# Half of k of two output chunks as seven half-size products, between the plain tiles of a decoder block's output stage

### What is the reference?

```python
h = rmsnorm(x, g_norm)
qa, ka, va, ga, qb, kb, vb, gb, fl, ma, mb = split(h @ w_in)
oa = rmsnorm(diff_attention(qa, ka, va), g_subln) * silu(ga)
ob = forgetting_attention(qb, kb, vb, log_f) * silu(gb)
m = sigmoid(ma) * (oa @ w_proj_a) + sigmoid(mb) * (ob @ w_proj_b)   # 256 x 2048
y = x + m @ w_out                                                    # 2048 x 2048 weights
out = rmsnorm(y, g_final)
```

### What does the change do?

The output chunks now run in the order 2, 0, 1 and then the last one. For chunks 0 and 1 the first half of k (eight k tiles) is taken as one 2 x 2 block product (two token blocks by two column chunks, over two halves of those k tiles) with seven products in place of eight. Each product is two short jobs of 6 matmuls, so 14 short jobs stand between 16 plain ones, and 30 jobs are where 24 were. The sums of blocks of `m` that the products need are formed by VectorE during the last two projection chunks (`m_sum`), from full-precision copies that ScalarE makes (`m32`), and split like the weights (`msum_hi_part`, `msum_lo_part`). The sums of weight blocks are formed by `add`, as in the merge gates, for four of the seven products. Two products are folded into the outputs by VectorE (`fold` with `near_residual`), three go straight into the accumulators of the plain tiles.

```diff
-JOBS = OUT_JOB + 32
+LAST_JOB = OUT_JOB + 30
+JOBS = LAST_JOB + TILES
...
+OUT_PLAIN = [(2, j) for j in range(TILES)] + [(0, j) for j in range(4, TILES)] + [(1, j) for j in range(4, TILES)]
+SUMS_BEHIND = [0, 0, 2, 1, 1, 1, 1, 1, 1, 1, 1, 1, 1, 1, 1, 0]
+OUT_ORDER = [kind for tile, sums in zip(OUT_PLAIN, SUMS_BEHIND) for kind in [tile] + ["s"] * sums]
+OUT_OF = {OUT_JOB + u: kind for u, kind in enumerate(OUT_ORDER) if kind != "s"}
+OUT_PLACE = {2: 0, 0: 1, 1: 2}
+SUM_JOB = ([MIXED_JOB + 16 * c + u for c in range(N_HEADS - 3) for u in SUM_STEPS] + [FOX_JOB + u for u in FOX_SUM_STEPS]
+           + [OUT_JOB + u for u, kind in enumerate(OUT_ORDER) if kind == "s"])
...
+MERGE_SUMS = GROUPS * FORMS * QUARTERS
+OUT_FORMS = (P1, P5, P6, P7, P4, P2, P3)
+OUT_TARGET = {P4: (1, 0), P2: (0, 0), P3: (0, 1)}
...
+        m32 = x_sb[:, 0:2 * 1024].rearrange("p (k n) -> p k n", k=TILES)
+        m_near, m_far = slice(0, 4), slice(4, TILES)
+        msums_raw = [y_sb[:, f // 2, (2 + f % 2) * CHUNK:(3 + f % 2) * CHUNK].rearrange("p (k n) -> p k n", k=4) for f in range(4)]
+        msum_hi = oT_hi[:, 0:HEADS, :].rearrange("p h n -> p (h n)").rearrange("p (f k n) -> p f k n", f=4, k=4)
...
+                    if g == GROUPS:
+                        n, half = {P1: (0, 0), P5: (1, 0), P6: (1, 1), P3: (1, 1), P7: (0, 0), P4: (0, 1), P2: (0, 1)}[f]
+                        return w_main[8 * (OUT + n) + 2 * half + q - 4]
...
+                        elif g == GROUPS:
+                            sp.wait_ge(msums_ready, 4)
...
-            for n in range(3):
-                banks_free(25 + n)
-                for j in range(TILES):
-                    if n == 0:
+            for job in range(OUT_JOB, LAST_JOB):
+                if job in OUT_OF:
+                    n, j = OUT_OF[job]
+                    first = 0 if n == 2 else 4
+                    if j == first:
+                        banks_free(25 + OUT_PLACE[n])
+                    if n == 2:
                         pe.wait_ge(mT_lo_ready, j + 1)
-                    tile(OUT_JOB + 8 * n + j, 1 - n % 2, hT_hi, hT_lo, 2 * j, 2, CHUNK, j == 0, j == TILES - 1)
-                    if n == 0 and j == 1:
+                    tile(job, 1 - OUT_PLACE[n] % 2, hT_hi, hT_lo, 2 * j, 2, CHUNK, j == first,
+                         j == TILES - 1, open_tok0=n == 0)
+                    if job == OUT_JOB + 1:
                         merged_transposes(3)
+                else:
+                    sum_tile(SUM_OF[job])
...
+                if n < 2:
+                    for b in range(2):
+                        act.activation(m32[:, 4 * n + 2 * b:4 * n + 2 * b + 2, :], (A, B)[b][:].rearrange("p (a n) -> p a n", a=2),
+                                       ACT.Copy, scale=0.5).then_inc(m32_ready, 1)
...
+            def msum_hi_part(i):
+                act.wait_ge(msums_ready, i + 1)
+                act.activation(msum_hi[:, i], msums_raw[i], ACT.Copy).then_inc(msums_hi_ready, 1)
...
+                    if n == 3:
+                        msum_hi_part(j)
...
+            def near_residual(m, n):
+
+                sl = slice(n * CHUNK, (n + 1) * CHUNK)
+                y_block = y_sb[:, m, sl] if (m, n) != (0, 1) else y_sb[:, 1, CHUNK:2 * CHUNK]
+                near_step[m, n] = counted(dve.tensor_tensor(y_sb[:, m, sl], y_block, x_res[:, m, sl], ALU.add))
...
+                if g == GROUPS:
+                    if f == P6:
+                        dve.wait_ge(kept, 2 * g + 2)
+                        dve.tensor_tensor(out_21, acc, out_11, ALU.add).then_inc(folded, 1)
+                        near_residual(0, 0)
+                        dve.wait_ge(folded, 5 * g + 1)
+                        chained(dve.tensor_tensor(out_22, out_21, out_12, ALU.add))
+                        near_residual(0, 1)
+                    if f == P7:
+                        dve.wait_ge(dve_step, near_step[0, 1])
+                        dve.tensor_tensor(out_22, acc, out_22, ALU.add)
+                        dve.tensor_tensor(out_21, acc, out_21, ALU.add).then_inc(folded, 1)
+                        dve.wait_ge(folded, 5 * g + 2)
+                        near_residual(1, 0)
+                        near_residual(1, 1)
+                    return
...
+            def m_sum(i):
+
+                if i == 0:
+                    dve.wait_ge(m32_ready, 4)
+                a, b, op = ((m32[:, m_near, tok1], m32[:, m_far, tok1], ALU.add),
+                            (msums_raw[0], m32[:, m_near, tok0], ALU.subtract),
+                            (m32[:, m_far, tok0], msums_raw[1], ALU.subtract),
+                            (m32[:, m_near, tok0], m32[:, m_near, tok1], ALU.subtract))[i]
+                if i in (1, 2):
+                    dve.wait_ge(msums_ready, i)
+                dve.tensor_tensor(msums_raw[i], a, b, op).then_inc(msums_ready, 1)
+
+            def msum_lo_part(i):
+                dve.wait_ge(msums_hi_ready, i + 1)
+                dve.tensor_tensor(msum_lo[:, i], msums_raw[i], msum_hi[:, i].bitcast(fp32), ALU.subtract).then_inc(msums_lo_ready, 1)
...
+                    if n == 2 and j == 3:
+                        m_sum(0)
+                        m_sum(1)
+                    if n == 3 and j == 0:
+                        m_sum(2)
+                        m_sum(3)
+                    if n == 3 and j >= 1:
+                        msum_lo_part(j - 1)
                 diff_gate(n)
...
+            for job in range(OUT_JOB, LAST_JOB):
+                if form_ended(job) is not None and form_ended(job)[1] not in (P1, P5):
+                    fold(*form_ended(job))
+                if job + 5 in SUM_OF and sum_parts(SUM_OF[job + 5])[1] in (P5, P6, P7, P4):
+                    add(SUM_OF[job + 5])
+                if job == OUT_JOB:
+                    msum_lo_part(3)
+                if job == OUT_JOB + 2:
+                    merged_lo(3)
+                t = job + RING
+                if t < LAST_JOB:
+                    split(t)
+                else:
+                    j = t - LAST_JOB
+                    dve.wait_ge(hi_ready, t + 1)
+                    dve.tensor_tensor(last_lo[:, (j + 2) % 4], raw_slot(t).rearrange("p (k n) -> p k n", k=2),
+                                      last_hi[:, (j + 2) % 4].bitcast(fp32), ALU.subtract).then_inc(lo_ready, 1)
+                if job in OUT_OF and OUT_OF[job] in ((2, TILES - 1), (1, 5), (1, TILES - 1)):
+                    residuals({(2, TILES - 1): 2, (1, 5): 0, (1, TILES - 1): 1}[OUT_OF[job]])
```

More of the change, by code:

```diff
@@ L42 @@
 OUT_JOB = DIFF_JOB + 16
-JOBS = OUT_JOB + 32
+LAST_JOB = OUT_JOB + 30
+JOBS = LAST_JOB + TILES
 HEAD_STEPS, SUM_STEPS = (0, 2, 4, 6, 8, 10, 12, 13), (1, 3, 5, 7, 9, 11, 14, 15)
 FOX_STEPS, FOX_SUM_STEPS = (0, 2, 4, 5, 8, 11, 14, 15), (1, 3, 6, 7, 9, 10, 12, 13)
-SUM_JOB = ([MIXED_JOB + 16 * c + u for c in range(N_HEADS - 3) for u in SUM_STEPS] + [FOX_JOB + u for u in FOX_SUM_STEPS])
+OUT_PLAIN = [(2, j) for j in range(TILES)] + [(0, j) for j in range(4, TILES)] + [(1, j) for j in range(4, TILES)]
[5 more added lines that the diff above has]
+           + [OUT_JOB + u for u, kind in enumerate(OUT_ORDER) if kind == "s"])
 SUM_OF = {job: s for s, job in enumerate(SUM_JOB)}
@@ L84, with quarters, last_sum_job, form_ended @@
 DIFF_OF = {diff_job(n, j): (n, j) for n in range(4) for j in range(4)}
+MERGE_SUMS = GROUPS * FORMS * QUARTERS
+OUT_FORMS = (P1, P5, P6, P7, P4, P2, P3)
+OUT_TARGET = {P4: (1, 0), P2: (0, 0), P3: (0, 1)}
 def sum_parts(s):
+    if s >= MERGE_SUMS:
+        return GROUPS, OUT_FORMS[(s - MERGE_SUMS) // 2], (s - MERGE_SUMS) % 2
     return s // (FORMS * QUARTERS), s // QUARTERS % FORMS, s % QUARTERS
+def quarters(g):
+    return QUARTERS if g < GROUPS else 2
+def last_sum_job(g, f):
+    place = f if g < GROUPS else OUT_FORMS.index(f)
+    return SUM_JOB[FORMS * QUARTERS * g + quarters(g) * (place + 1) - 1]
+def form_ended(job):
+    if job in SUM_OF:
+        g, f, q = sum_parts(SUM_OF[job])
+        if q == quarters(g) - 1:
+            return g, f
+    return None
 def in_ring(job):
@@ L100, in add_no @@
     g, f, q = sum_parts(s)
-    return 16 * g + {P5: 0, P6: 4, P7: 8, P4: 12}[f] + q + 1
+    return 16 * g + quarters(g) * {P5: 0, P6: 1, P7: 2, P4: 3}[f] + q + 1
 def build(nc, x, xT, xg, consts_in, w_main, w_fl, g_final, out):
@@ L220, in build @@
                                                               sem("sums_lo_ready"))
+        m32_ready, msums_ready, msums_hi_ready, msums_lo_ready = (sem("m32_ready"), sem("msums_ready"), sem("msums_hi_ready"),
+                                                                   sem("msums_lo_ready"))
         added, kept, folded, gates_ready = sem("added"), sem("kept"), sem("folded"), sem("gates_ready")
@@ L264, in weights, with blocks_of, form_bank @@
         def weights(job):
-            return chain[:, SUM_OF[job] % QUARTERS, :] if in_chain(job) else raw_slot(job)
+            return chain[:, sum_parts(SUM_OF[job])[2], :] if in_chain(job) else raw_slot(job)
```

(123 more changed lines are left out.)

1 line of the change is left out of this document (added).

### Where does the old version spend its time?

The page is one execution under the profiler, slowest core; times in us unless marked ns, Lnnn a source line. Parts: engine busy times, 40 slices in busy tenths (PEclk is TensorE's granted clock), DMA queues, the critical chain, the costliest instruction groups (busy, mean ns, idle before and its releaser), DMA issues.

```text
span 738.2 us, 9729 instructions
## 1 busy us (share of the span) xinstructions
PE 728.4 (99%) x3538; PEld 609.4 (83%) x3538; DVE 560.0 (76%) x724; ACT 438.3 (59%) x652; POOL 84.2 (11%) x105
## 2 busy tenths in 40 slices
PE   8999999999999999999999999999999999999996
PEld 6998888888888888888888888888888888888886
DVE  6775798779669778877978976988998657655552
ACT  7963667466656565666656667667567544444531
POOL 0000223103010201010302010202020000001110
PEclk9999999999999999999999999999999999999999
DMA  8668465776956676785586766566677656756632
GB/s 330 212 209 332 146 228 203 250 225 236 340 171 237 220 248 224 271 289 192 203 273 199 270 247 262 198 259 224 221 249 248 200 193 228 292 191 187 193 140 115
DMA packets 47230, 168.97 MB, mean 229 GB/s; under 512 B 5256, under 2 KB 5264, under 8 KB 46672
## 3 DMA queue, kind: packets, MB, share of 16 engines
q1 hardware_dynamic: 46064, 164.97, 64.6%
q10 hardware_dynamic: 864, 1.84, 0.7%
q0 software_dynamic: 256, 1.54, 0.5%
HBM read 166.23 MB, written 2.11 MB: 228 GB/s over the span
## 4 chain that ended last, share of the span: by engine, by line
PE 94%; DVE 2%; issue 2%; DMA 1%; ACT 1%; SPq 0%; DVEq 0%; POOLq 0%; POOL 0%; ACTq 0%
PE Z L342 29%; PE Z L343 28%; PE Z L344 28%; PE Z L503 3%; PE A L444 1%; DVE w_lo L845 1%; PE A L410 1%; DMA w_raw<-in_w_main 1%; PE B L426 1%; PE Dk L435 1%; PE B L423 1%; DVE gates L912 1%; PE C L453 0%; ACT w_hi L614 0%; PE A L461 0%
## 5 line engine op out<-in xcount | busy, mean ns | idle before, releaser
L845 DVE TENSOR_TENSOR w_lo<-w_raw,w_hi 128x1024 fp32r<-128x1024 f32 (+1 forms) x240 | 290.5, 1215 | 113.4 <-ACT w_hi L614 110.9
L614 ACT ACTIVATE w_hi<-w_raw 128x1024 fp32r<-128x1024 f32 (+1 forms) x235 | 243.7, 1044 | 184.5 <-PE Z L344 162.3
L342 PE MATMUL Z<-w_hi,hT_hi 128*128 128x512 f32 (+2 forms) x720 | 274.4, 381 | 0.5 <-DVE w_lo L845 0.5
L344 PE MATMUL Z<-w_hi,hT_lo 128*128 128x512 f32 (+2 forms) x720 | 272.7, 379 | 0.0
L343 PE MATMUL Z<-w_lo,hT_hi 128*128 128x512 f32 (+2 forms) x720 | 272.7, 379 | 0.0
L342 PEld LDWEIGHTS Z<-w_hi,hT_hi 128*128 128x128 f32 x720 | 135.3, 188 | 26.9 <-issue 0.6
L344 PEld LDWEIGHTS Z<-w_hi,hT_lo 128*128 128x128 f32 x720 | 135.3, 188 | 25.4
L343 PEld LDWEIGHTS Z<-w_lo,hT_hi 128*128 128x128 f32 x720 | 135.3, 188 | 24.5
L342 PE MATMUL Z<-w_hi,sum_hi 128*128 128x512 f32 x256 | 101.2, 395 | 0.0
L344 PE MATMUL Z<-w_hi,sum_lo 128*128 128x512 f32 x256 | 99.8, 390 | 0.0
L343 PE MATMUL Z<-w_lo,sum_hi 128*128 128x512 f32 x256 | 99.7, 390 | 0.0
(11 more groups left out here) (184 smaller groups left out, 567.4 us busy)
## 6 DMA issues: line engine op xcount, KB each, us to landing
w_raw<-in_w_main SPq DMA_DIRECT2D x283, 512.0 KB, 4.1
x_and_g<-in_w_main SPq DMA_DIRECT2D x16, 512.0 KB, 7.1
w_raw<-in_w_fl SPq DMA_DIRECT2D x8, 264.0 KB, 3.0
o_T<-in_x SPq DMA_DIRECT2D x1, 2048.0 KB, 7.9
x_and_g<-in_xT SPq DMA_DIRECT2D x4, 256.0 KB, 5.9
gates<-c_rows_dram POOLq DMA_DIRECT2D x1, 1024.0 KB, 6.1
z_sb<-in_g_final SPq DMA_DIRECT2D x1, 1024.0 KB, 9.9
x_and_g<-in_xT ACTq DMA_DIRECT2D x3, 256.0 KB, 7.3
```

The lines of the kernel that those rows point to most:

```text
L342: pe.matmul(acc, a_hi, b_hi, start=first, stop=False)
L344: return pe.matmul(acc, a_lo, b_hi, start=False, stop=last)
L614: act.activation(w_hi[:, t % RING, 0:cols_of(t)], weights(t), ACT.Copy).then_inc(hi_ready, 1)
L845: dve.tensor_tensor(w_lo[:, t % RING, 0:n], weights(t), w_hi[:, t % RING, 0:n].bitcast(fp32), ALU.subtract).then_inc(lo_ready, 1)
```

### How fast was the old version?

| | |
|---|---|
| time, median of 3 (lowest to highest) | 740.09 us (740.04 to 740.54) |
| time of the profiled execution | 740.02 us |
| its span | 738.2 us |
| its mean granted TensorE clock | 0.998 |
| TensorE matmuls busy | 728.4 us, 99% of the span, 3538 instructions |
| VectorE busy | 560.0 us, 76%, 724 instructions |
| ScalarE busy | 438.3 us, 59%, 652 instructions |
| TensorE's share of the chain that ended last | 94% |
| HBM read | 166.23 MB, 228 GB/s over the span with the writes |

### What did the forecast say?

TensorE was taken to bound the kernel where the change acts: 740.1 us less 2.7 for saved matmuls, plus 0.8 of stalls at the gates and 0.6 at the folds, gave 738.8 us, between 737.4 and 740.4 us.

### Faster or slower?

Run time stayed within half a per cent, up by 0.36%.

The change made the kernel slightly slower: 742.64 us against 740.07 us (medians of six runs each), a ratio of 1.0036 with a 95% interval of 1.0025 to 1.0046. That lies above the forecast range of 737.4 to 740.4 us. The profiled execution took 742.65 us, with a span of 740.5 us.

A forecast was written before the change was run, and what follows sets the result against it.

The forecast's parts named there:

- The saved matmuls: On TensorE's path: seven half-size products for eight, 84 matmuls for 96, 12 fewer at 0.227 us, giving 2.7 us.
- The stall at the gates: Two block sums ahead of the third chunk's gate, 0.6 us room: 0.7 us stall there, 0.1 at the next chunk.
- The stall at the folds: Output stage: two folds of about 2.5 us wait for TensorE; the second, behind an addition and chunk 2's residual, stalls 0.6 us.
- No stall in the last chunk: Output stage's last chunk: the forecast's sum has no term for a stall there.
- Loads and splits keep up: Output jobs: a plain and short pair lasts 4.1 us, VectorE's two splits and an addition 3.5 us, so no stall.
- The amount of VectorE's added work: Six more splits, eight weight additions, some sixteen operations on 512 columns: about 27 us, against a stage of 62 us.
- The strongest way to end slower: VectorE without reserve for the folds, each stalling TensorE its full 2.5 us: 743.2 us; slower was given 0.14.

### Why was the prediction wrong?

The main cause: the change saves 12 matmuls, 2.7 us of TensorE's time, and pays 5.0 us for it in stalls, of which the forecast had 1.4. Most of the rest comes from engines that wait for one another or for the same memory, which the forecast had at nothing. Cut at the same instructions, the output stretch grew from 70.70 to 71.76 us and the stretch of the gates ahead of it from 23.58 to 24.78 us; the kernel went from 740.07 to 742.64 us.

- **The saved matmuls (forecast 2.7 us): right.** The output stretch holds 302 matmuls for 314, at 0.227 us each.
- **The stall at the gates, where block sums are put ahead of a gate with 0.6 us of room (forecast 0.8 us): right in kind, 1.20 us in size.** TensorE started the third chunk's transposes 0.75 us later within the stretch, where the forecast had 0.7, waited 0.18 us at the last chunk's, where it had 0.1, and the stretch took 1.20 us longer. With the two sums moved behind the gate it took 24.24 us in place of 24.78: the stall went at the one chunk and grew from 0.18 to 0.60 us at the next.
- **The stall at the folds (forecast 0.6 us, with loads and splits taken to keep up everywhere else in this stage): the step that failed.** The stalls around the second fold measured 2.4 us in three gaps. The one right behind the fold took 0.84 us, and 0.82 to 0.85 in every variant, near its forecast. The other two, 1.55 us together, lie ahead of it, and the forecast had nothing for them. It counted VectorE's steps at their usual 1.15 us, one behind the other, and left out two things that make VectorE late. ScalarE's squares of chunk 2 stand ahead of a weight job in its program and wait 3.75 us for VectorE's residual; that weight job's high part is then late, and VectorE idles 1.76 us for it. And the residual also releases GpSimd's product with the final gain. In the measured kernel VectorE idles beside most of that product, and its next two steps take 1.42 and 1.21 us; with the squares moved out of the way the same two steps run beside it and take 2.00 and 2.31 us in place of 1.22. Neither alone is the cause: with the squares moved alone the stalls there were 2.3 us and the kernel took 742.67 us, with two of the three products left out alone 2.2 us and 742.15 us, with both 1.3 us and 740.51 us. The two hide each other, since VectorE is spared the slow steps while it idles for ScalarE. With both gone the kernel is as fast as before the change, not faster.
- **No stall in the last chunk (nothing in the forecast's sum for it): wrong, 0.94 us.** There too GpSimd multiplies, while VectorE takes 6.45 us for four low parts. Chunk 1's residual follows them in VectorE's program, ScalarE's squares wait for that residual, and the next weight job's high part stands behind the squares. With the product of chunk 0 alone left out the four took 4.7 us and the gap fell to 0.1 us. With the products of chunks 2 and 0 both left out the gap was 0.54 us at the same short steps, behind weights that had just landed, so a late load has a share in this stall that was not measured by itself.
- **Loads and splits keep up (argued from the earlier stage of alternating jobs, where TensorE was busy for 100 of 100 us): too broad.** That stage has no squares that ScalarE must make of VectorE's sums between its weight jobs. With the squares moved and two products left out, 1.27 us of stalls stayed around the second fold; VectorE stood 0.74 us for a load just ahead of them, and what that load costs was not measured by itself. The amount of VectorE's added work was right: about 27 us in the forecast, 26.6 us over the two stretches.
- **The strongest way to end slower (743.2 us, by folds of 2.5 us that TensorE waits out): near in time, by another mechanism.** The folds took their forecast 2.5 us, and TensorE had no gap at the first one. What was lost beyond the forecast lay ahead of the second fold and in the last chunk.

The spans of the two traced executions differ by 2.3 us, and these two stretches hold 2.26 of it; the medians differ by 2.57, and the 0.3 us between are not seen in this pair of traces. Traces of the changed kernel and its variants reach the first stretch 0.1 to 1.4 us later than the one trace of the kernel before does, at places that the change does not touch (a matmul that waits up to 0.9 us near 80 us behind a broadcast that landed late, another up to 1.0 us near 298 us). Why was not tried; it is one reason why small moves among these kernels can't be read from their medians, and why stretches were compared instead.

### What carries over to other kernels?

When a change takes work from the bounding engine and gives it to one with idle time, ask what that idle time was covering: here it hid a wait between two engines' program orders and a third engine's work on the same memory. Walk the programs of all engines through the new order, also for work that does not feed the bounding engine (squares, gains), and see what each released step releases in turn. If taking away one suspected brake changes little, take away two together before dropping either.

### What did the runs show of the hardware?

With the squares moved, VectorE steps with both inputs in SBUF took 2.00 and 2.31 us beside GpSimd's multiplications, and 1.22 and 1.23 us at the same place when those were left out as well; GpSimd's pair took 3.52 us there, and 2.55 us where VectorE was idle for most of it. The second multiplication of that pair by itself:

```profile
681.39 2.27 POOL L1394 TENSOR_TENSOR gates<-gates,z_sb 128x512 f32<-128x512 f32 x1
```

The ends fall in turn: the first multiplication by 681.4, VectorE's low part at 682.50, the second multiplication at 683.66, VectorE's weight sum at 684.74, 1.1 to 1.2 us apart. The Trainium skill, page "SBUF — State Buffer", section "SBUF: two separate sides", says that a VectorE instruction with two SBUF inputs and a GpSimd instruction that reads SBUF exclude each other, and that the one that starts first keeps the shared ports to its end. The trace agrees with that in kind: the two VectorE steps grew by 0.8 and 1.1 us and GpSimd's pair by 1.0, none by more than the one instruction that it would have to wait for (1.2 to 1.3 us).

A gap on TensorE costs more than its idle time: at a granted clock of 1.00, the second matmul behind each of the four gaps started 0.30 or 0.31 us after the first, where 0.23 is normal.
